# A hybrid decoder step on one core: group seams without VectorE, first tiles ranked in the route stage, sample loads issued during prompt attention

## The chip, the core and the metric

The kernel runs on one core of one Trainium2 chip. The metric is the device time of one execution in microseconds (us), as a median over runs. A profiled execution gives every instruction's start and duration, and the prediction is worked out against that execution. A measurement of this kernel can tell about 0.2% (9 us) from no change.

## What is computed

One layer of a decoder in fp32, for 1024 prompt tokens (8 tiles of 128) and 64 sample tokens (8 sequences of 8 new tokens; they fill tile 8, twice over). Per token:

```
h = x @ w_in                       # gMLP u, v | q, k, v (8 heads x 128) | memory q | gates
A = u * (tril(W_s) @ LN(v) + b_s)  # inside a chunk of 128 positions
B = stick-breaking attention       # prompt: over earlier prompt keys; sample: over 2048 paged keys + new ones
C = softmax attention into 256 memory tokens
x1 = LN(alpha*x + (sum of sigmoid(gate) * branch @ w_br) @ w_out)
y  = LN(alpha*x1 + PEER(x1))       # 8 heads; per head top-16 of 128 + 128 keys, top-16 of the 256 pairs
PEER = sum over 128 chosen experts of softmax share * gelu(u_e . x1) * v_e
```

PEER dominates: each of the 9 tiles gathers 128 expert rows per token (for the sample tile, 64 real tokens). One indirect DMA fetches one row for each of 128 partitions, 128 x 8 KB = 1.05 MB; below this is called a row.

## The kernel before, in words

**Groups and stages.** `build` (L2401) works through three groups of tiles (`GROUPS`, L2392: tiles 0 and 1, 2 to 4, 5 to 8). `front` (L2427) writes out the stages of a group in order: `project` (L287), `local_branches` (L462), `attend_prompt` (L696), for the last group also `attend_sample` (L1330), then `gated_sum` (L956), `mix_and_norm` (L1089) and `route` (L1218), which makes the PEER queries and scores. Stages use TensorE (PE), VectorE (DVE), ScalarE (ACT) and the Sync engine's DMA queue (SP). Behind each stage stands a gate (`Gate.close`, L106): SP, PE, ACT and DVE drain, add 1 to a semaphore, and wait until all four have. At route and project DVE counts itself in at the start (`leave_vector`) and only passes the gate behind.

**Seam.** Behind route's gate SP raises `tile_ready` (L2509) by the group's tiles, clears all the group's semaphores one by one (L2511), and a second gate closes the group. ACT waits in route for its stores of scores before it drains (`s_stored.wait_all`).

**Background.** PEER of finished tiles runs beside the stages of the next group. GpSimd (POOL, `Peer.gather`, L1868) gathers rows into a ring of 8 buffers; a buffer is free when DVE has added its row (`added`). A step is one row: DVE's dot with x1 (L2089), ACT's gelu per pair of rows (L1980), DVE's weighing (L2095) and add to y (L2110) two rows later. `shares` (L2392) says how many steps a stage carries; `Background.steps` spreads them evenly over the stage's places, and ACT and DVE take them between their own instructions. Both issue in order, so a stage's ACT work waits when DVE is behind with dots, and DVE's adds wait for ACT's gelus. A group's background stops at row 96 of the last tile before it (`LATE`, L1770: unit 24 of 32, a unit being 4 rows).

**Rankings.** Ahead of a tile's rows come its ranking (`TopK`, L1641): per head `keys`, per pair of heads `pairs`, then `lookup` twice and `experts`, which gives the row indices, and the softmax `share` and `total`. These 17 parts (`PARTS`, L1768) are laid between the steps of the tile before: over units 1 to 31 (`EARLY_PARTS`) or, where the tile before is the last of its group, over units 24 to 31 (`LATE_PARTS`, L1786), since scores of the next group's first tile do not exist earlier. Scores go from PE over ACT to DRAM, and POOL loads them (`load_score`) once `tile_ready` allows. Only tile 0 is ranked out of SBUF inside its own group's route stage (`ranking = g == 0`): ACT copies each head's two scores into `peer.score` (L1294) and DVE ranks them.

**Tail.** Behind the third group `Peer.rest` (L2192) does the rest: the last 32 rows of tile 4, tiles 5 to 7, and tile 8 with 64 rows. The ring grows to 16 buffers; ACT makes a diagonal matrix of each row's coefficients (L2308) and PE adds the row with it into PSUM (L2295), so DVE only does dots (L2347), weighing and rankings. In tile 8 partitions 0 to 63 take half of a token's experts, partitions 64 to 127 the other half; at the end a DMA brings the upper half down and DVE folds it in (`scalar_close` L2012, `norm` L2113, L2125).

**Loads ahead.** Most stages' first tiles are loaded by SP in the stage before (`ProjectAhead`, `LocalAhead`, `PromptAhead`, `SumAhead`, `MixAhead`, `RouteAhead`). `attend_sample` has none: SP loads the page table, seven constants, the sequence's memory (mk, mv), and then 4 pages of 512 KB at a time of keys and values (two buffers of each), all from the stage's start.

```
parts over units:  EARLY_PARTS, LATE_PARTS = spread(1), spread(LATE)          # L1786
the gate:          eng.drain().then_inc(self.sem, 1); eng.wait_ge(self.sem, self.n)   # L109
the seam:          sp.sem_inc(peer.tile_ready, group["tiles"])                # L2509
                   for s in made: sp.sem_clear(s)                             # L2510
```

## Time and profile before

| | us |
|---|---|
| median of 3 runs | 4526.39 |
| the runs | 4517.98 to 4527.51 |
| the profiled execution, its own time | 4542.1 |
| its span, first to last instruction | 4540.4 |
| busy in the span: PE, DVE, POOL, ACT | 3303.4, 3000.3, 1345.3, 1106.0 |
| DMA | 1577.65 MB, 347 GB/s over the span |

Busy times are of engines that work side by side, so none of them is the time; where two engines are both below the span, the waits between them decide. A releaser in square brackets is what ended the idle time before an instruction. Matmul ends are modelled. The DMA share is the mean busy share of the core's 16 DMA engines.

### The profile page before, as it was taken

To read this page: it belongs to the slowest core of one execution; us is meant where nothing else is said; L and a number is where in the kernel's file an instruction comes from. 1 tells how busy PE (TensorE), PEld (TensorE's weight loads), DVE (VectorE), ACT (ScalarE), POOL (GpSimd) and SP (SyncE) were. 2 spreads that over 40 slices of the span, in tenths; PEclk is the share of its full clock that TensorE was granted. 3 is DMA by queue.
4 is the path that set the end of the run, shared out by engine and by line. 5 is a ranking of instruction groups with operands and counts; after the bars stand their busy time and mean duration, and the time that the engine had idled before them with its cause. 6 is when DMAs were issued, how large, how long until landed. Compare 5 with 4: busy or idle time off the path is not lost. (4 is left out here: it accounts for less than half of the span.)

```text
span 4540.4 us, 38559 instructions
## 1 busy us (share of the span) xinstructions
PE 3303.4 (73%) x10704; PEld 1733.2 (38%) x10704; DVE 3000.3 (66%) x5883; ACT 1106.0 (24%) x2190; POOL 1345.3 (30%) x1171
## 2 busy tenths in 40 slices
PE   8979885469977994564554559876667777777776
PEld 7667542345534443442111124333323333333332
DVE  0112688887775888895545549878686766666654
ACT  1220101363311112563433322321111121121111
POOL 0000143232332332222212213333334444444432
PEclk9999997679988995786666669988889899889988
DMA  6434699698997899669999979999989999999988
GB/s 252 157 117 176 247 423 403 239 332 352 397 374 320 333 422 351 235 234 344 419 401 397 400 300 380 383 412 350 354 342 421 421 421 421 421 421 421 421 356 331
DMA packets 312435, 1577.65 MB, mean 347 GB/s; under 512 B 36695, under 2 KB 96267, under 8 KB 155982
## 3 DMA queue, kind: packets, MB, share of 16 engines
q0 software_dynamic: 158144, 1150.37, 62.9%
q1 hardware_dynamic: 123710, 377.41, 21.6%
q10 hardware_dynamic: 30416, 47.98, 2.8%
q8 instruction: 65, 1.06, 0.1%
q14 instruction: 100, 0.82, 0.0%
HBM read 1525.44 MB, written 49.94 MB: 347 GB/s over the span
## 5 line engine op out<-in xcount | busy, mean ns | idle before, releaser
L1896 POOL DMA_INDIRECT peer_row<-in_peer_uv,peer_staged x608 | 766.7, 1261 | 1695.8 <-DVE peer_y L2110 1653.9
L2089 DVE SCALAR_TENSOR_TENSOR peer_row<-peer_row,peer_x 128x1024 f32<-128x1024 f32 x608 | 739.7, 1217 | 129.9 <-DMA peer_row<-in_peer_uv,peer_staged 88.6
L2110 DVE SCALAR_TENSOR_TENSOR peer_y<-peer_row,peer_coef,peer_y 128x1024 f32<-128x1024 f32 x608 | 780.0, 1283 | 11.4 <-DVE peer_coef L2095 0.3
L2295 PE MATMUL tail_y<-peer_row,tail_diag 128*128 128x512 f32 x960 | 472.7, 650 | 187.8 <-ACT tail_diag L2308 187.6
L2295 PE MATMUL tail_y<-tail_row,tail_diag 128*128 128x512 f32 x960 | 469.3, 647 | 142.4 <-ACT tail_diag L2308 142.4
L364 PE MATMUL pr_b<-pr_xT,pr_w 128*128 128x256 f32 (+2 forms) x1152 | 394.3, 506 | 76.4 <-DMA pr_w<-in_w_in 36.4
L2295 PEld LDWEIGHTS tail_y<-peer_row,tail_diag 128*128 128x128 f32 x960 | 194.4, 208 | 464.7 <-issue 266.5
L2260 POOL DMA_INDIRECT tail_row<-in_peer_uv,tail_staged x240 | 272.8, 1137 | 313.9 <-PE tail_y L2295 271.3
L2295 PEld LDWEIGHTS tail_y<-tail_row,tail_diag 128*128 128x128 f32 x960 | 194.2, 207 | 416.7 <-issue 231.0
L2260 POOL DMA_INDIRECT peer_row<-in_peer_uv,tail_staged x232 | 256.8, 1107 | 313.2 <-PE tail_y L2295 256.6
L1004 PE MATMUL gs_gp<-gs_xT,gs_w 128*128 128x384 f32 (+1 forms) x768 | 302.9, 548 | 41.7 <-DMA gs_w<-in_w_gate 19.7
L1980 ACT ACTIVATE peer_coef<-peer_hid 128x2 f32<-128x2 f32 x304 | 61.6, 203 | 1078.6 <-DVE peer_row L2089 1074.1
L364 PEld LDWEIGHTS pr_b<-pr_xT,pr_w 128*128 128x128 f32 x1152 | 226.8, 198 | 242.4 <-issue 140.9
L1023 PE MATMUL gs_bp<-gs_brT,gs_w 128*128 128x256 f32 (+2 forms) x768 | 265.6, 500 | 35.9 <-DMA gs_brT<-scratch_mT 28.3
L1269 PE MATMUL rt_b<-mg_zT,rt_w 128*128 128x256 f32 (+2 forms) x768 | 255.8, 495 | 12.3 <-DVEq L103 6.6
L2347 DVE SCALAR_TENSOR_TENSOR peer_row<-peer_row,tail_x 128x1024 f32<-128x1024 f32 x128 | 156.6, 1225 | 107.6 <-DMA peer_row<-in_peer_uv,tail_staged 107.5
L2347 DVE SCALAR_TENSOR_TENSOR tail_row<-tail_row,tail_x 128x1024 f32<-128x1024 f32 x128 | 156.6, 1224 | 101.2 <-DMA tail_row<-in_peer_uv,tail_staged 101.1
L2347 DVE SCALAR_TENSOR_TENSOR peer_row<-peer_row,peer_x 128x1024 f32<-128x1024 f32 x112 | 136.9, 1223 | 127.4 <-DMA peer_row<-in_peer_uv,tail_staged 103.3
L2308 ACT ACTIVATE tail_diag<-tail_ident,peer_coef 128x128 f32<-128x128 f32 x480 | 153.3, 390 | 276.2 <-DVE peer_coef L2100 273.8
L1004 PEld LDWEIGHTS gs_gp<-gs_xT,gs_w 128*128 128x128 f32 x768 | 147.8, 194 | 190.3 <-issue 126.5
L1023 PEld LDWEIGHTS gs_bp<-gs_brT,gs_w 128*128 128x128 f32 x768 | 149.4, 196 | 144.5 <-issue 94.9
L2320 ACT ACTIVATE peer_coef<-peer_hid 128x4 f32<-128x4 f32 x120 | 24.6, 205 | 732.8 <-DVE peer_row L2347 378.7
(228 smaller groups left out, 4376.7 us busy)
## 6 DMA issues: line engine op xcount, KB each, us to landing
sa_kc<-in_cache_k SPq DMA_DIRECT2D x128, 512.0 KB, 14.6
sa_vc<-in_cache_v SPq DMA_DIRECT2D x128, 512.0 KB, 14.4
pr_w<-in_w_in SPq DMA_DIRECT2D x27, 2048.0 KB, 11.9
rt_w<-in_w_q SPq DMA_DIRECT2D x24, 1024.0 KB, 9.3
gs_w<-in_w_gate SPq DMA_DIRECT2D x24, 1024.0 KB, 10.5
peer_row<-in_w_gate SPq DMA_DIRECT2D x12, 1024.0 KB, 6.6
gs_w<-in_w_br SPq DMA_DIRECT2D x24, 512.0 KB, 6.0
gs_w<-in_w_br SPq DMA_DIRECT2D x12, 1024.0 KB, 8.8
```

The source lines that it names most:

```text
L364: last = pe.matmul(out, lhsT(k), rhs(k), start=k == 0, stop=k == KD - 1)
L1004: last = pe.matmul(gate_ps[j % 2][:, 0:n], wbuf[u % 3][:, k, mf * P:(mf + 1) * P], own.xT[:, k, c0:c0 + n], start=k == 0, stop=k == KD - 1)
L1023: last = pe.matmul(branch_ps[j % 2][:, 0:n], wbuf[ub % 3][:, k, mf * P:(mf + 1) * P], brT[:, KOFF[b] + k, c0:c0 + n], start=k == 0, stop=k ...
L1269: last = pe.matmul(bank[j % 4][:, 0:n], wbuf[u % 3][:, k, b * P:(b + 1) * P], xT[:, k, c0:c0 + n], start=k == 0, stop=k == KD - 1)
L1896: pool.indirect_dma_start(out=self.row[b][:], out_offset=None, in_=dr["peer_uv"], in_offset=bass.IndirectOffsetOnAxis(ap=self.staged[place ...
L1980: act.activation(self.coef[:, c], self.hid[:, c], ACT.Gelu_apprx_tanh).then_inc(self.gelued, 1)
L2089: v.scalar_tensor_tensor(out=self.row[b][:, 0:D], in0=self.row[b][:, 0:D], scalar=1.0, in1=self.x1[:], op0=ALU.mult, op1=ALU.mult, accum_o ...
L2110: v.scalar_tensor_tensor(out=self.y[:], in0=self.row[b][:, D:2 * D], scalar=self.coef[:, col:col + 1], in1=self.y[:], op0=ALU.mult, op1=AL ...
L2260: pool.indirect_dma_start(out=row[at % self.RING][:], out_offset=None, in_=dr["peer_uv"], in_offset=bass.IndirectOffsetOnAxis(ap=staged[ha ...
L2295: done = pe.matmul(part[:], diag[r % (2 * ROWS)][:], row[place(j, k)][:, D + hf * 512:D + (hf + 1) * 512], start=j == start and k == 0, st ...
L2308: act.activation(diag[r % (2 * ROWS)][:], ident[:], ACT.Copy, scale=self.coef[:, ROWS * j + k:ROWS * j + k + 1]).then_inc(diaged, 1)
L2347: v.scalar_tensor_tensor(out=u, in0=u, scalar=1.0, in1=self.x1_of(n)[:], op0=ALU.mult, op1=ALU.mult, accum_out=self.hid[:, col:col + 1]).t ...
```

## The change

- **Seam.** Behind route only SP, PE and ACT meet, on a semaphore of their own (`close_without_vector`); DVE runs on. The second gate is gone; behind the third group there is no gate at all. Semaphores are kept by stage and used again by the next group; SP clears a stage's behind that stage's gate. SP, not ACT, waits for route's stores of scores.
- **Rankings.** The first tile of every group (0, 2, 5) is ranked in its own route stage, head by head, between the places. Its scores are neither stored nor loaded; `LATE_PARTS` holds only lookup, experts, share and total. POOL no longer waits for `tile_ready` at row 96 of tile 1; in the tail it waits behind the first 8 rows.
- **Shares.** As in the diff.
- **Last tile.** Two 64 x 64 identities, one above the other, take the place of the identity, so PE's product adds both halves into 64 rows; the DMA and the fold are gone.
- **Sample.** `SampleAhead` loads table, constants, first memory and first key and value chunk in `attend_prompt`, behind its last head's load. In the loop the next sequence's memory is loaded once this one's is used.

```diff
@@ class Gate
+    def close_without_vector(self, block):
+        self.n_without_vector += 3
+        def meet(eng):
+            eng.drain().then_inc(self.sem_without_vector, 1)
+            eng.wait_ge(self.sem_without_vector, self.n_without_vector)
+        block.sync(meet)
+        block.tensor(meet)
+        block.scalar(meet)
@@ class Semaphores
+    def clear(self, block, *stages):
+        @block.sync
+        def _(sp):
+            for stage in stages:
+                for s in self.of[stage].values():
+                    sp.sem_clear(s)
@@ def route
-        ranking = g == 0
-        ranked = bg.peer.score if ranking else None
+        ranked, base = bg.peer.score, PH * g
...
             if following:
                 following.load(sp)
+            for slot in range(2):
+                sp.wait_ge(s_stored.sems[slot], 16 * len(range(2 - slot, tiles, 2)))
...
-                if ranking and u and b == 0 and c == NC - 1:
+                if u and b == 0 and c == NC - 1:
                     first_scores(u - 1)
...
+                if u == 0 and g:
+                    act.wait_ge(bg.peer.picked, bg.peer.KSTEP * tile0)
...
-                if ranking and u and b == 1 and c == NC - 1:
+                if u and b == 1 and c == NC - 1:
                     first_keep(u - 1)
...
-            s_stored.wait_all(act)
...
             for i in range(places):
                 bg.vector(v, "route", i, places)
-            if ranking:
-                bg.rank(v)
+                u = (i - 1) // per_unit - 1 if i <= len(jobs) else 7
+                if i % per_unit == 0 and 0 <= u < 7 or i == len(jobs) + 1:
+                    bg.rank(v, tile0, u)
@@ class SampleAhead
+    def load(self, sp):
+        dr, c0 = self.dr, PT * P
+        sp.dma_start(self.table[:], dr["table"]).then_inc(self.table_loaded, 16)
+        sp.wait_ge(self.table_loaded, 16)
+        self.load_keys(sp, 0, 0)
+        self.load_memory(sp, 0)
...
+            sp.dma_start(dst, src).then_inc(self.const_loaded, 16)
+        self.load_values(sp, 0, 0)
@@ def attend_sample
+            own.load_keys(sp, 0, 1)
+            own.load_values(sp, 0, 1)
...
+            with sp.Fori(0, NSEQ - 1) as i:
+                acts.wait(sp, i, "mout")
+                apart(sp, dr["unwaited"])
+                own.load_memory(sp, i + 1)
                 for c in range(NCH):
...
+                    refill(i, c)
@@
-EARLY_PARTS, LATE_PARTS = spread(1), spread(LATE)
+EARLY_PARTS, LATE_PARTS = spread(1, PARTS), spread(LATE, PARTS[RANKED:])
@@ class Peer
+    def rank(self, v, tile, h):
+        if h == 0:
+            if tile == 0:
+                self.open(v)
+            self.pick = TopK(self, v, tile)
+        for _ in self.pick.parts([("keys", h)] + [("pairs", h - 1)] * (h % 2)):
+            pass
...
-        act.dma_start(self.out[0:NEW, :], self.y[NEW:P, :]).then_inc(self.brought, 16)
...
-            v.wait_ge(self.brought, 16)
-            v.tensor_tensor(self.y[0:NEW], self.y[0:NEW], self.out[0:NEW], op=ALU.add).then_inc(self.folded, 1)
-            v.wait_ge(self.folded, 1)
@@ def rest
-                    if s == 1:
-                        pool.wait_ge(self.tile_ready, self.n_tiles)
-                        next_scores(first)
...
             first_rows()
+            pool.wait_ge(self.tile_ready, self.n_tiles)
...
-                            done = pe.matmul(part[:], diag[r % (2 * ROWS)][:],
+                            rows = self.tokens_of(n)
+                            done = pe.matmul(part[rows], diag[r % (2 * ROWS)][:, rows],
...
-                    act.activation(diag[r % (2 * ROWS)][:], ident[:], ACT.Copy,
+                    rows = self.tokens_of(n)
+                    act.activation(diag[r % (2 * ROWS)][:, rows], (halves if n == last else ident)[:], ACT.Copy,
@@ GROUPS
-    dict(tiles=3, shares=dict(project=68, local=23, prompt=34, sum=62, mix=18, route=27)),
-    dict(tiles=4, shares=dict(project=74, local=27, prompt=38, sample=84, sum=95, mix=25, route=47)),
+    dict(tiles=3, shares=dict(project=68, local=23, prompt=35, sum=62, mix=18, route=24)),
+    dict(tiles=4, shares=dict(project=83, local=27, prompt=38, sample=84, sum=94, mix=24, route=37)),
@@ def front
             gate.close(block, vector_left=True)
+            sems.clear(block, "project", *(["merge"] if g else []))
...
-            gate.leave_vector(block)
             route(nc, block, sem("merge"), dr, bg, g, tile0, tiles, chunks, zT, route_own, project_following)
-            gate.close(block, vector_left=True)
+            if project_following:
+                gate.close_without_vector(block)
@@ def build
-                            sp.sem_inc(peer.tile_ready, group["tiles"])
-                            for s in made:
-                                sp.sem_clear(s)
-
-                        gate.close(block)
+                        sp.sem_inc(peer.tile_ready, group["tiles"])
```

## Rows read from the trace of the kernel before

**Rows 1.** The page: DMA busy in tenths over 40 equal slices.
```profile
DMA  6434699698997899669999979999989999999988
```

**Rows 2.** Stages (windows): window, length, PE, PEld, DVE, ACT, POOL busy (instructions), PEclk, DMA share, GB/s.
```profile
498.50:504.80 6.30, 0.00 (x0) 0.00 (x0) 4.87 (x17) 0.04 (x1) 0.00 (x0) 0.50 0.01 3
...
1327.20:1429.60 102.40, 96.32 (x352) 60.59 (x352) 59.17 (x84) 15.21 (x34) 23.32 (x20) 0.97 0.78 310
...
1434.10:1733.40 299.30, 255.10 (x576) 111.91 (x576) 257.69 (x577) 32.23 (x80) 100.35 (x86) 0.92 0.96 385
...
1864.80:2066.30 201.50, 131.99 (x696) 102.16 (x696) 191.11 (x278) 135.41 (x226) 51.88 (x40) 0.84 0.67 233
2066.30:2671.60 605.30, 301.97 (x2056) 106.29 (x2056) 311.26 (x610) 223.50 (x331) 125.29 (x92) 0.66 0.97 389
...
3120.30:3260.90 140.60, 129.13 (x384) 65.98 (x384) 100.48 (x143) 20.35 (x45) 48.43 (x42) 0.95 0.94 375
...
3266.70:3390.00 123.30, 70.87 (x144) 29.59 (x144) 109.47 (x323) 17.72 (x50) 49.96 (x49) 0.79 0.84 333
...
3720.00:4050.00 330.00, 252.77 (x512) 104.09 (x512) 219.12 (x512) 55.11 (x168) 146.19 (x134) 0.90 1.01 421
```

**Rows 3.** The chain that ended last: start, duration, what (norms of tiles 4 and 5; the end).
```profile
3392.82 1.24 DVE peer_out L914
...
3720.78 1.24 DVE peer_out L914
...
4527.50 2.86 DMA peer_out<-peer_y
...
4530.45 1.23 DVE peer_y L2125
```

**Rows 4.** First seam (timeline): start, duration, engine, line, [idle before, releaser].
```profile
505.00 0.23 DVE L1721 TENSOR_SCALAR peer_half<-peer_topi 128x128 uint32<-128x128 uint32 x1 [0.56 <-DVEq L103]
...
505.07 7.15 PE L364 MATMUL pr_b<-pr_xT,pr_w 128*128 128x384 f32 x14 [11.80 <-DVEq L103]
```

**Rows 5.** Second seam and start of the third group (timeline).
```profile
1430.28 0.56 POOL L1876 DMA_DIRECT2D peer_score<-scratch_scores  x1 [36.94 <-SPq L2509]
...
1434.09 1.38 SPq L350 DMA_DIRECT2D pr_w<-in_w_in  x2
...
1440.19 1.23 DVE L2089 SCALAR_TENSOR_TENSOR peer_row<-peer_row,peer_x 128x1024 f32<-128x1024 f32 x1 [23.00 <-DMA peer_row<-in_peer_uv,peer_staged]
...
1446.61 3.78 PE L364 MATMUL pr_b<-pr_xT,pr_w 128*128 128x512 f32 x4 [22.27 <-DMA pr_w<-in_w_in]
```

**Rows 6.** SP's last load in prompt attention; PE's first product of the sample stage (timeline).
```profile
1999.82 0.43 SPq L692 DMA_DIRECT2D at_vh<-out_v  x1
...
2079.62 3.62 PE L1451 MATMUL sa_m<-sa_mk,sa_qmpad 128*32 128x256 f32 x8 [16.20 <-DMA sa_mv<-in_mem_v]
```

**Rows 7.** The tail begins (timeline).
```profile
3261.28 0.56 POOL L2228 DMA_DIRECT2D peer_score<-scratch_scores  x1 [22.19 <-SPq L2509]
```

**Rows 8.** Windows, instructions on `peer_score` alone: tile 0's ranking; the tail's start.
```profile
428.00:505.00 77.00, 42.26 (x196) 3.03 (x8) 0.00 (x0) 0.92 0.35 131
3266.70:3390.00 123.30, 58.71 (x218) 0.00 (x0) 0.56 (x1) 0.79 0.84 333
```

**Rows 9.** Groups by line and shape, whole span: a step's two long DVE instructions.
```profile
L2110 DVE SCALAR_TENSOR_TENSOR peer_y<-peer_row,peer_coef,peer_y 128x1024 f32<-128x1024 f32 x608 | 780.0, 1283 | 11.4 <-DVE peer_coef L2095 0.3
...
L2089 DVE SCALAR_TENSOR_TENSOR peer_row<-peer_row,peer_x 128x1024 f32<-128x1024 f32 x608 | 739.7, 1217 | 129.9 <-DMA peer_row<-in_peer_uv,peer_staged 88.6 <-DMA peer_x<-scratch_x 21.8 <-ACTq L109 17.6
```

**Rows 10.** Groups by shape: route's 16 query jobs on PE, third and second group.
```profile
L1269 PE MATMUL rt_b<-mg_zT,rt_w 128*128 128x512 f32 x256 | 112.1, 601 | 5.7 <-DVEq L109 5.7
...
L1269 PE MATMUL rt_b<-mg_zT,rt_w 128*128 128x384 f32 x256 | 85.4, 498 | 5.5 <-DVEq L103 5.5
```

**Rows 11.** One line of the program: count, duration min/median/max, first and last start.
```profile
L364 PE MATMUL pr_b<-pr_w,pr_xT x432: 592/592/697, 99.2 to 1713.1; 128*128 128x512 f32 x144
```

**Rows 12.** Window at the sample stage's start.
```profile
2066.30:2090.00 23.70, 7.47 (x19) 2.78 (x19) 2.12 (x13) 2.65 (x5) 0.00 (x0) 0.57 0.90 307
```

More of the change, by code:

```diff
@@ L118, in close, with __init__, stage, sem @@
         block.vector(pass_by if vector_left else meet)
+class Semaphores:
+    def __init__(self, nc, own):
+        self.nc, self.own, self.of = nc, own, {}
+    def stage(self, stage):
+        kept = self.of.setdefault(stage, {})
+        taken = set()
+        def sem(label):
+            assert label not in taken
+            taken.add(label)
+            if label not in kept:
+                kept[label] = self.own.enter_context(self.nc.semaphore(f"{stage}_{label}"))
+            return kept[label]
+        return sem
+    def clear(self, block, *stages):
[4 more added lines that the diff above has]
+                    sp.sem_clear(s)
 class Store:
@@ L1303, in _ @@
                 bg.scalar(act, "route", j + 1, places)
-                if ranking and u and b == 1 and c == NC - 1:
+                if u and b == 1 and c == NC - 1:
                     first_keep(u - 1)
-            done = 0
-            if ranking:
-                first_keep(7)
-                bg.open(act)
-                done = 1
-            for n in range(done, tiles):
+            first_keep(7)
+            bg.open(act)
+            bg.scalar(act, "route", 1 + len(jobs), places)
+            for n in range(1, tiles):
                 s_stored.wait_free(act, n % 2)
@@ L1336, in attend_sample @@
+def attend_sample(nc, block, sem, dr, bg, own):
     HH = 2
@@ L1442, in _ @@
+            for c in range(NCH - 2):
+                refill(NSEQ - 1, c)
         @block.tensor
@@ L1806, in __init__ @@
         self.dr, self.n_tiles, self.late, self.tail = dr, n_tiles, late, max(late)
+        self.firsts = [0] + [n + 1 for n in late]
         self.lng = ph.sb("lng", [P, D])
@@ L2141, in vector_step @@
         if k == 0:
-            if following and j == 0:
+            if following and j == 0 and n not in self.late:
                 self.pick = TopK(self, v, n + 1)
```

254 lines of the change are left out of this document (128 added, 126 removed).

## The prediction

> **What bounds the kernel now.** I read the DMA line of the page first: nine tenths or more in most slices once the background runs, with a dip around slices 16 and 17 [rows 1]. Then one window per stage, to see which are short of DMA and which of compute [rows 2]. In the tail DMA moves 421 GB/s while DVE is busy 219 of 330 us, and the norms of tiles 4 and 5 lie 328 us apart, 2.56 us for each of 128 rows [rows 3]: the tail is bound by the transfer of rows. Four stretches are not: the second group's route (DMA 0.78, PE 96 of 102 us), the third group's prompt attention (0.67, 233 GB/s), the seams (PE at nothing), and the tail's start, where DVE is busy 109.5 of 123.3 us and DMA at 0.84 [rows 2]. A gain has to come from these or from bytes that are no longer moved. Third come the timelines of both seams, of the sample stage's start and of the tail's start [rows 4 to 7].
>
> **The change part by part.** The terms are taken against the profiled execution, 4542.1 us (span 4540.4); it lies 15.7 over the median of 4526.4, and the sum is carried over to the median.
>
> *First seam.* PE stands 11.8 us ahead of the second group. But DVE ranks tile 0 until just before that: it goes on to the lookups at 505.00 after a gap of 0.56 [rows 4], and the first background rows hang on these, so they come half a microsecond sooner. PE gains up to the window's 6.3 [rows 2]. I take -2, ends 0 and -6.
>
> *Clears.* The second seam runs from POOL's load at 1430.28, released by SP's `tile_ready`, to SP's first weights at 1434.09 [rows 5]: 3.8 us for one group's clears. They do not vanish; they stand behind the other gates, on SP, ahead of the next stage's loads. Where first tiles were loaded a stage earlier, that covers them; the three sums and the first local stage begin with a load from SP. A quarter of 3.8 at four places: +3.5, ends 0 and three times 3.8, 11.4.
>
> *Ranking in the second group's route.* Tile 0's ranking is 42.3 us of DVE work [rows 8]; with the idle share of the tail's start, 123.3 for 109.5 [rows 2], 48. A step's two long instructions take DVE 1.22 and 1.28 us [rows 9]; in this stage 24 steps came to 59.2, 2.47 each. With 23 steps (229 remain, 206 are taken before) DVE needs 57 plus 42 to 48, so 99 to 105 of the stage's 102. PE's 16 jobs take 85.4 [rows 10], and the 16 small score products between the jobs replace those that stood behind them. A head can be ranked once ACT has kept its scores, the first after four jobs, 22 us in; from there DVE has no pause. ACT, in order, waits at its places for dots, and so for rankings ahead of them; the last tile's evacuation stands behind that. 22 + seven heads 42 + 14 steps of 2.6 = 100, evacuations and store 11: 111 for 102. I take +9; ends -6 (PE paces it, one stored tile less) and +20 (a pause of ACT at each head). ACT's new wait on `picked` is for a ranking done a tile earlier and holds nobody.
>
> *Second seam and third group's projection.* POOL stood 37 us at row 96 of tile 1, then loaded scores and rows beside SP's weights; DVE's first row came after 23 us of idling, PE's first weights after 22.3 [rows 5]. After the change the ring is full beforehand and the 2 MB of weights come almost alone: PE should start 9 us behind the gate instead of 17. DVE loses the ranking of tile 2 (42) and gets 9 steps more (22): 258 - 42 + 22 = 238 of 299 [rows 2], no bound. PE goes from 1446.6 [rows 5] to 1713 [rows 11], 267, and 6 to store: 282 for the 303.8 from gate to gate, -22; I take -21. Ends 0 and -25. DMA's share of 0.96 speaks against it; but POOL's count is 86 rows now [rows 2] and would be 83, since eight lie in the ring at either end.
>
> *Sample loads.* Table, constants, memory and first chunks are 6 MB, at the stage's 389 GB/s [rows 2] 15.4 us. In its first 23.7 us it moves only 307 GB/s [rows 12], 5 us of slack, and PE's first product waits 16.2 for memory [rows 6]. So some 20 us leave the stage. The loads go out behind the last head's at 1999.82 [rows 6], 66 us ahead of the stage, where a third of DMA is free (9 MB); without that cover prompt attention would grow by up to 15. I take -17, ends -5 and -25. SP's wait for the memory output now stands ahead of the refills; they wait for later products of PE anyway, so nothing behind it is delayed.
>
> *Third group's route.* PE's jobs take 112.1 [rows 10]; DVE was at 100.5 of 140.6. Steps fall from 41 to 34 (six, now three, of the shares fall past the limit), so DVE gets 84 + 42 to 48 = 126 to 132, plus 11 idle before the first head. +6; ends -6 and +20. The wait for stores moves from ACT to SP; behind it on SP stands only `tile_ready`, as before.
>
> *Tail's start.* From `tile_ready`, seen at POOL's load at 3261.28 [rows 7], to tile 4's norm at 3392.82 [rows 3] are 131.5 us. Without the ranking DVE has 109.5 - 42 = 67 there (of the 58.7 on `peer_score` [rows 8] the lookups stay), so DMA paces it: 32 rows of 2.56 = 82 (the last 32 of tile 4 and 8 of tile 5, less 8 in the ring), first landing 4, last add to that line 4.4: 90.5. -41; ends -25 (POOL late) and -45. What is late next: nothing on DVE, since `experts` comes at unit 26 instead of 29 and tile 5's rows follow without a gap.
> The Trainium skill (DMA: Bandwidth & Descriptors, "Where 436 GB/s comes from") says that between HBM and SBUF the HBM side, about 358 GB/s per core, is the limit. By that figure a row would take an estimated 2.93 us and this term would be -29; the tail's 421 GB/s [rows 2] disagrees, and I go by the row.
>
> *The end.* The DMA of 2.86 us at 4527.50 and the fold up to 4531.7 go [rows 3]: -4.2, nothing beside them. PE's products for 64 output rows still stream 512 columns and keep their price; less would be hidden by the rows.
>
> *Shares elsewhere.* One step more in the second group's prompt attention, one less each in the third's sum and mix: +2.5 - 1.5 = +1, ends -5 and +3. Two tiles' scores are neither stored nor loaded, 4 MB; that is inside the terms above.
>
> Sum: -2 + 3.5 + 9 - 21 - 17 + 6 - 41 - 4.2 + 1 = -65.7. Against 4542.1 that is 4476, against the median 4461.
>
> **The rivals.**
> *Rankings become the bound of both routes* (their ends of +20, and half the projection's gain): -65.7 + 25 + 10 = -31, 4496. For it: DVE's sum passes PE's in the second group. Against: the steps there were cut.
> *Slower:* every ranking stops ACT in the route, ACT stops PE, and a stage becomes PE plus ranking, 50 each for the +15 of the sum: -65.7 - 15 + 100 = +19, 4546. It decides once both routes together grow by over 81, 40 each. Against: PE has three more banks, 21 us of jobs in the third group, and one head's ranking is 5 to 6.
> *The bytes are only moved:* DMA bounds the projection, where 9 steps cost 9 x 2.5 = 22, and the sample loads slow prompt attention by 15: -65.7 + 37 = -29, 4498. For it: shares of 0.96 [rows 2]. Against: POOL's count, and the 0.67.
> *More:* the routes keep PE's pace (-15) and projection and first seam reach their ends (-4, -4): -89, 4438.
> That the sample loads do not come ahead would need SP to reach them after 2066; from 1999.82 it has nothing else to do, so this gets no chance.
>
> **How the numbers follow.** Forecast 0.55, its own range 4440 to 4482; rankings as bound 0.13, bytes only moved 0.12, more 0.15, slower 0.05. From 4425 to 4497 lie the forecast, most of the larger gain and half of the two smaller ones, about 0.8. A measurement can tell 0.2%, 9 us; every case but the slower one gains more, and I take 0.03 off them for mixtures that cancel: faster 0.92, same 0.03, slower 0.05.
>
> **What would show it.** Right: ranking lines on DVE in the second and third route and none in the tail's first units; tile 4's norm about 91 us behind the last `tile_ready`; PE's first sample product within 5 us of its stage; POOL without its 37 us; routes of 105 to 115 and 140 to 152 us. Wrong: PE waiting for ACT through the routes, the third prompt attention over 210 us, or a projection still at 299.

## The result, and the profile after

The changed kernel takes **4501.4 us** (4495.3 to 4504.3, four runs) where the kernel before takes 4527.0 beside it: ratio **0.9943**, interval 0.9922 to 0.9964. Run again with other experiments it took 4498.5, ratio 0.9937 (0.9925 to 0.9949). That is 26 to 32 us faster. 4461 was forecast, and the range ended at 4497, so the result lies just outside it. The profiled execution took 4504.3 us, with a span of 4502.6; against the profiled one of before (4542.1) that is 37.8 less. Sums by stage below are against that pair; the two profiled executions of before lie 7 and 16 over their medians and those of after within 3 of theirs, so 12 of the 37.8 belong to the pair and not to the medians. Why stays unexplained.

The first view is again one window per stage of the changed kernel, columns as in [rows 2]: the second group's route, the third group's projection, its prompt attention, the sample stage, the third route, the tail's start, the middle of the tail.
```profile
1325.20:1442.20 117.00, 97.25 (x352) 61.88 (x352) 96.40 (x276) 15.89 (x40) 24.65 (x24) 0.94 0.76 290
1442.20:1728.60 286.40, 250.00 (x576) 110.30 (x576) 243.63 (x427) 34.35 (x84) 119.08 (x92) 0.94 1.01 412
1858.00:2060.60 202.60, 130.01 (x696) 98.13 (x696) 188.93 (x263) 136.81 (x228) 54.71 (x41) 0.84 0.75 268
2060.60:2663.90 603.30, 302.74 (x2056) 108.59 (x2056) 312.93 (x625) 222.00 (x329) 122.52 (x92) 0.67 0.95 379
3104.00:3265.30 161.30, 133.12 (x384) 69.11 (x384) 138.51 (x334) 20.19 (x47) 45.72 (x41) 0.90 0.77 297
3265.30:3355.00 89.70, 70.49 (x144) 29.23 (x144) 54.86 (x107) 17.04 (x50) 49.41 (x45) 0.87 1.01 420
3690.00:4020.00 330.00, 249.65 (x514) 103.17 (x515) 219.06 (x520) 55.43 (x171) 148.62 (x134) 0.92 1.01 421
```
Beside [rows 2] the reader sees the trade. The projection and the tail's start now run DMA at 1.01, where they had 0.96 and 0.84; both routes have got longer (117.0 for 102.4, 161.3 for 140.6), with DVE busier and DMA emptier (0.77 for 0.94 in the third). Prompt attention took the loads ahead with its length almost unchanged (202.6 for 201.5), and the sample stage, which was to lose 17, lost 2.

The chain of waits of the changed kernel: the norms of tiles 4 and 5, and the end.
```profile
3358.96 1.24 DVE peer_out L962
...
3686.51 1.24 DVE peer_out L962
...
4496.73 1.24 DVE peer_out L962
...
4497.99 1.22 DVE peer_out L964
```
From `tile_ready` (3265.3) to tile 4's norm it is 93.7 us now, 131.5 before [rows 3, 7]. Tile 5 takes 327.6, for 328.0 before. The DMA and the fold ahead of the last norm are gone.

In the sample stage PE's first product stood 13.3 us behind the gate, at 2079.62 [rows 6]. Two timelines of the changed kernel, PE's and SP's, with the gate at 2060.6:
```profile
2062.13 3.62 PE L1535 MATMUL sa_m<-sa_mk,sa_qmpad 128*32 128x256 f32 x8 [5.59 <-DVE sa_qmpad L1624]
...
2028.14 0.34 SPq L1429 DMA_DIRECT2D sa_vc<-in_cache_v  x1
2062.29 1.49 SPq L1429 DMA_DIRECT2D sa_kc<-in_cache_k  x2
```
The loads did come ahead, and PE starts 11.8 us sooner; by the end of the stage that lead is gone. So two questions were left for the chip: what lengthened the routes, and where the lead in the sample stage went.

### The profile page after: what moved, and what is told of

Its sections match the earlier page's. It is cut to its first block and busy times, and to the rows that moved or that the text cites. A ratio compares the mean times of both kernels' runs of the same rounds, so it can differ in the third digit from the quotient of the medians.

```text
span 4502.6 us, 38516 instructions
## 1 busy us (share of the span) xinstructions
PE 3299.1 (73%) x10704; PEld 1720.1 (38%) x10704; DVE 3003.2 (67%) x5882; ACT 1104.4 (25%) x2201; POOL 1360.8 (30%) x1169
## 5 line engine op out<-in xcount | busy, mean ns | idle before, releaser
L2378 PE MATMUL tail_y<-peer_row,tail_diag 128*128 128x512 f32 (+1 forms) x960 | 475.1, 652 | 169.4 <-ACT tail_diag L2392 169.4
L2378 PE MATMUL tail_y<-tail_row,tail_diag 128*128 128x512 f32 (+1 forms) x960 | 464.1, 641 | 133.1 <-ACT tail_diag L2392 133.1
L2339 POOL DMA_INDIRECT peer_row<-in_peer_uv,tail_staged x232 | 267.6, 1154 | 319.2 <-PE tail_y L2378 261.0
L2378 PEld LDWEIGHTS tail_y<-peer_row,tail_diag 128*128 128x128 f32 (+1 forms) x960 | 187.2, 200 | 456.2 <-issue 263.9
L2378 PEld LDWEIGHTS tail_y<-tail_row,tail_diag 128*128 128x128 f32 (+1 forms) x960 | 185.2, 197 | 411.1 <-issue 234.4
L2057 ACT ACTIVATE peer_coef<-peer_hid 128x2 f32<-128x2 f32 x304 | 61.8, 203 | 1055.0 <-DVE peer_row L2175 1047.4
L2431 DVE SCALAR_TENSOR_TENSOR peer_row<-peer_row,tail_x 128x1024 f32<-128x1024 f32 x128 | 156.6, 1225 | 113.3 <-DMA peer_row<-in_peer_uv,tail_staged 113.2
L2431 DVE SCALAR_TENSOR_TENSOR tail_row<-tail_row,peer_x 128x1024 f32<-128x1024 f32 x112 | 136.5, 1223 | 95.4 <-DMA tail_row<-in_peer_uv,tail_staged 95.3
```

The costliest lines, as they stand in the source:

```text
L2057: act.activation(self.coef[:, c], self.hid[:, c], ACT.Gelu_apprx_tanh).then_inc(self.gelued, 1)
L2339: pool.indirect_dma_start(out=row[at % self.RING][:], out_offset=None, in_=dr["peer_uv"], in_offset=bass.IndirectOffsetOnAxis(ap=staged[ha ...
L2378: done = pe.matmul(part[rows], diag[r % (2 * ROWS)][:, rows], row[place(j, k)][:, D + hf * 512:D + (hf + 1) * 512], start=j == start and k ...
L2431: v.scalar_tensor_tensor(out=u, in0=u, scalar=1.0, in1=self.x1_of(n)[:], op0=ALU.mult, op1=ALU.mult, accum_out=self.hid[:, col:col + 1]).t ...
```

## The experiments

Each kernel is the changed one with the edit shown, in its main lines where `...` stands; ratios are to the kernel before, beside it. Stage lengths come from one profiled execution each. The sample stage, which is the same code in seven of these profiles, came out at 593 to 603 there (mean 597.6); the third route, the same code in eight, within 2 us of 161.

**What the third route's ranking costs: tile 5 back in the tail.**
```diff
-        self.firsts = [0] + [n + 1 for n in late]
+        self.firsts = [0] + [n + 1 for n in late if n != 4]
...
-            for n in range(1, tiles):
+            for n in range(1 if ranking else 0, tiles):
```
(`ranking` is false for the third group; the scores are stored, loaded behind `tile_ready` and ranked from unit 24 on, as before.)

> Tile 5's scores are stored and ranked at the tail's start, as in the kernel before; the other rankings stay in the routes, and the route keeps its 34 steps. My theory, the ranking in the third group's route was not hidden behind PE but stands for some 20 us behind the last query job: that route falls from 161 to 135 to 141, the tail's start grows by about 40, and the kernel is 18 to 24 slower than the changed one. Rival, the route grew for another reason (the tail's start, the wait for stores, the clock): the route stays above 155 and the kernel is 35 to 45 slower.

It took 4507.6 us, ratio 0.9952 (0.9939 to 0.9966). Its windows, the third route and the tail's start:
```profile
3095.10:3233.90 138.80, 126.49 (x384) 63.64 (x384) 86.25 (x123) 19.55 (x41) 42.45 (x37) 0.97 0.87 328
...
3234.00:3356.80 122.80, 72.03 (x142) 30.27 (x143) 104.68 (x311) 16.22 (x48) 53.09 (x50) 0.77 0.84 336
```
The route falls by 22.5 to 138.8, back to PE's pace; the tail (from `tile_ready` to the end) grows by 34.6, to 1272.0. So the move of tile 5's ranking buys 34.6 and costs 22.5. The route's growth comes and goes with the ranking; the rival falls. By the stages that makes this kernel 12 slower than the changed one, by the ratios 4 to 7; I had expected 18 to 24, with a dearer tail.

**Is it DVE's sum of work?** I took 14 rows out of the third route, then only moved rows to earlier places.
```diff
-    dict(tiles=4, shares=dict(project=83, local=27, prompt=38, sample=84, sum=94, mix=24, route=37)),
+    dict(tiles=4, shares=dict(project=83, local=27, prompt=38, sample=84, sum=94, mix=24, route=20)),
```


> 14 of the 34 background rows of the third group's route are left to the tail's start, where each takes 2.56 us: +36 there. My theory, DVE's work (ranking and rows one after another) stands behind PE's last job and sets the end of that route: it falls by 14 times 2.5, but not below PE's pace of about 140 (that of the kernel with the late tile 5), so to 140 and by some 21; the kernel is about 15 slower. Rival, each ranking stops ACT and PE in turn, or the store of the last scores sets the end: the route falls by less than 10, and the kernel is 26 to 36 slower.

4527.0 us, ratio 0.9995 (0.9986 to 1.0004). The third route:
```profile
3098.80:3251.20 152.40, 127.67 (x384) 64.92 (x384) 103.74 (x285) 19.34 (x43) 29.05 (x26) 0.93 0.57 217
```
DVE has 35 us less to do and idles for 49 of 152, and the route is only 8.9 shorter. My theory that DVE's sum of work sets the end falls. The 14 rows cost 37 in the tail, 2.7 each, so the kernel is 26 to 28 slower, as the rival had it.
```diff
+    FIRST_PLACES = 4
...
+        if stage == "route":
+            early, first = self.early, self.FIRST_PLACES
+            if i < first:
+                return (i + 1) * early // first - i * early // first
+            i, places, n = i - first, places - first, n - early
         return (i + 1) * n // places - i * n // places
...
+    dict(tiles=3, shares=dict(project=68, local=23, prompt=35, sum=62, mix=18, route=24, early=7)),
+    dict(tiles=4, shares=dict(project=83, local=27, prompt=38, sample=84, sum=94, mix=24, route=34, early=12)),
```
The share of 34 leaves the number of rows as it is in the changed kernel, where three of the 37 fall past the limit.

> The routes' background rows are spread otherwise, and nothing else: 7 of 24 and 12 of 34 fall on the places before the first head can be ranked, in place of 4 or 5 and 6 or 7. My theory, DVE idles there for some 10 us in each route and then has no pause until the end: the second group's route falls from 120 by 3 to 8, the third's from 161 to 162 by 8 to 14, the kernel by 11 to 20. Rival, the rows of these places come no sooner than POOL's gathers land, or ACT's order, not DVE's idle time, sets the end: both routes stay within 3.

4490.3 us, ratio 0.9916 (0.9901 to 0.9931). The third route went to 148.8, 12.5 less; the second to 113.2, 3.8 less; the tail gave 7 back. Both routes are where the theory had them; the kernel, 8 to 11 under the changed one, is at the lower end of its 11 to 20 or short of it. But a second reading explains the routes as well: fewer rows stand at the late places.

**What the late places do.** The timeline of ACT at the end of the third route of the changed kernel showed it (start, duration, engine, line, what, idle before and releaser):
```profile
3213.25 0.60 ACT L1352 ACTIVATE rt_queries<-rt_b 128x512 f32<-128x512 f32 x1 [4.00 <-PE rt_b L1318]
3222.71 0.20 ACT L2057 ACTIVATE peer_coef<-peer_hid 128x2 f32<-128x2 f32 x1 [8.86 <-DVE peer_row L2175]
3222.82 0.58 ACT L1352 ACTIVATE rt_queries<-rt_b 128x512 f32<-128x512 f32 x1
...
3230.91 0.20 ACT L2057 ACTIVATE peer_coef<-peer_hid 128x2 f32<-128x2 f32 x1 [5.63 <-DVE peer_row L2175]
3231.02 1.92 ACT L1364 ACTIVATE rt_st<-rt_score 128x1024 f32<-128x1024 f32 x2
...
3244.84 0.20 ACT L2057 ACTIVATE peer_coef<-peer_hid 128x2 f32<-128x2 f32 x1 [11.90 <-DVE peer_row L2175]
3244.95 1.92 ACT L1364 ACTIVATE rt_st<-rt_score 128x1024 f32<-128x1024 f32 x2
...
3249.72 0.20 ACT L2057 ACTIVATE peer_coef<-peer_hid 128x2 f32<-128x2 f32 x1 [2.85 <-DVE peer_row L2175]
```
Each evacuation (L1364), and before that the last queries' (L1352), starts 0.1 us behind a background row's gelu (L2057), which waited for DVE's product. DVE stands in the ranking of a head meanwhile. Over that route the waits of ACT read, before and after (total, times, longest):
```profile
ACT peer_coef L1980 <- DVE peer_row L2089: 11.6, 6, 4.2
```
```profile
ACT peer_coef L2057 <- DVE peer_row L2175: 51.0, 11, 11.9
```
So ACT lost 51 us where it had lost 11.6. Whether that sets the end is told by taking the rows out of the last places and leaving their number as it is.
```diff
+        if stage == "route":
+            places = 17
+            if i >= places:
+                return 0
...
-    dict(tiles=4, shares=dict(project=83, local=27, prompt=38, sample=84, sum=94, mix=24, route=37)),
+    dict(tiles=4, shares=dict(project=83, local=27, prompt=38, sample=84, sum=94, mix=24, route=34)),
```


> The changed kernel, with the routes' background rows spread evenly over the first 17 places and none over the last three or four, where ACT evacuates the other tiles' scores; the number of rows stays 24 and 34. Theory E, the end of a route is ACT's: in order, it waits at each place for the products of a row, which stand on DVE behind the ranking of heads, and the evacuation and store of the last scores stand behind that; without rows in the last places ACT evacuates as soon as PE has the scores, the third route falls from 161 to 140 to 150 and the second from 120 to 108 to 115, though DVE's work is the same; kernel 5 to 15 less. Theory D, DVE's sum of work sets the end (the rows then only crowd the earlier places): both routes within 4 of 120 and 161.

4486.3 us, ratio 0.9908 (0.9891 to 0.9924). The third route:
```profile
3095.40:3244.10 148.70, 130.08 (x384) 66.12 (x384) 130.08 (x328) 19.97 (x47) 42.51 (x38) 0.92 0.80 314
```
With the same rows and the same ranking the third route is 12.6 shorter. But ACT's waits for rows have not gone; their total is larger than the 51.0 above:
```profile
ACT peer_coef L2061 <- DVE peer_row L2179: 68.3, 12, 13.0
```
So the total is no measure of what they cost. What counts is what stands behind the last of them: the route ends when the last store of scores has landed. ACT issues it 149.0 us into the route in the changed kernel and 142.9 us into it here:
```profile
3252.96 0.34 ACTq L174 DMA_DIRECT2D scratch_scores<-rt_st  x1
```
```profile
3238.31 0.34 ACTq L174 DMA_DIRECT2D scratch_scores<-rt_st  x1
```
That is 6.1 us of the 12.6. The other 6.5 are the store's own: this 1 MB took 10.4 us in the changed kernel (10.3 to 10.8 in the eight profiles with its third route), and 3.9 here as in the kernel before. The chains of waits of the changed kernel and of the one before have it:
```profile
3252.96 10.39 DMA scratch_scores<-rt_st
```
```profile
3256.69 3.87 DMA scratch_scores<-rt_st
```
From issue to landing the windows of the changed kernel and of this one read:
```profile
3252.90:3263.40 10.50, 0.00 (x0) 0.00 (x0) 10.36 (x16) 0.03 (x1) 3.19 (x2) 0.70 0.98 367
```
```profile
3238.30:3242.20 3.90, 0.00 (x0) 0.00 (x0) 3.72 (x10) 0.00 (x0) 0.68 (x1) 0.50 0.66 269
```
In the changed kernel POOL gathers five rows from 3246.8 to 3257.6, into buffers that DVE has just freed; here it gathers one, at 3241.5. So the late rows go with two delays, one in ACT's order and one of the store. The second was not tried alone, but it shows by itself with 14 rows fewer: there the last store left ACT 9.4 us sooner than in the changed kernel and still took 10.7. Against the kernel before, where ACT issued the last store 136.5 us into the route, 12.5 of the route's growth lie ahead of that store and 6.5 in it. Theory E holds for the first part; the second none of the theories had.

The second route stayed at 117.3, where E had 108 to 115: there its forecast fails. The waits for rows in that route, in the changed kernel and in this one:
```profile
ACT peer_coef L2057 <- DVE peer_row L2175: 49.8, 10, 12.0
```
```profile
ACT peer_coef L2061 <- DVE peer_row L2179: 54.1, 8, 12.1
```
They were moved and not removed. The longest now stands right ahead of the copies of the last two heads' scores, and ACT issues the last store 113.1 us into the route instead of 108.9; it lands in 3.9 instead of 6.6. DVE has hardly a pause there from the second third on (17.9 to 18.6 of each 20 us from 1365 to 1425 in the changed kernel), but it has hardly one in the third route either (17.4 to 19.3 from 3140 on). Whether DVE's work or ACT's order sets the end of the second route stays open; rows moved into its first 20 us helped (113.2).

The tail took 6 of the third route's gain back, since in the 20 us behind `tile_ready` DVE is now busy throughout; the two windows are those of the changed kernel and of this one:
```profile
3265.30:3285.30 20.00, 11.38 (x20) 4.76 (x21) 15.14 (x20) 2.97 (x10) 12.37 (x11) 0.69 1.02 419
```
```profile
3244.10:3264.10 20.00, 9.11 (x16) 3.75 (x16) 20.00 (x20) 1.49 (x5) 16.54 (x11) 0.63 0.91 350
```
Part of DVE's work is now behind the point where the stores are done. By the stages that leaves 7 of the 12.6; that the kernel lies 12 to 15 under the changed one was not measured side by side.

**The second group: tile 2 ranked in the third group's projection again.**
```diff
-        self.firsts = [0] + [n + 1 for n in late]
+        self.firsts = [0] + [n + 1 for n in late if n != 1]
...
-            if late and n == self.tail:
+            if late:
                 with pool.Fori(start, late_from) as i:
                     both_halves(pool, n, i)
-                return
+                if n == self.tail:
+                    return
+                load_score(pool, n + 1)
+                start = late_from
```


> Tile 2's scores are stored and ranked in the third group's projection, with POOL's wait for them, as before; the seam without a wait for DVE stays, as do the shares. Theory, the ranking is paid once wherever DVE or DMA is the bound: the second group's route falls from 117 by 12 to 18, the third group's projection grows by 17 to 22, and the kernel is 2 to 8 slower than the changed one. Rival, the early ranking itself lost time: the projection grows by less than 10, and the kernel is faster by 5 or more.

4527.9 us, ratio 0.9995 (0.9986 to 1.0004), 29 over the changed kernel beside it. The second route and the projection:
```profile
1324.70:1427.30 102.60, 96.48 (x352) 60.69 (x352) 56.61 (x80) 15.45 (x34) 22.17 (x19) 0.97 0.77 299
1427.30:1758.50 331.20, 259.43 (x576) 112.34 (x576) 280.57 (x622) 32.82 (x84) 116.48 (x97) 0.89 0.94 374
```
The route is 14.4 shorter than the changed kernel's, the projection 44.8 longer. Both theories fall: the ranking isn't paid once wherever it stands. With the ranking POOL's wait for `tile_ready` came back, too:
```profile
POOL peer_score L1969 <- SPq L2604: 31.8, 1, 31.8
```
So in a projection that also takes 83 rows, the ranking and this stop cost 45 together, which are not separated; in the route the ranking costs 14 to 15. Without this move the whole change shows no gain (0.9995). That the nine rows more that the shares put into that projection are the reason is argued, not tried.

**The sample stage.** Four kernels, two edits: where the first loads stand, and where SP's refill loop turns.
```diff
-                attend_prompt(nc, block, sem("prompt"), dr, bg, g, tile0, prompt_tiles, prompt_own, sample_own, first)
+                attend_prompt(nc, block, sem("prompt"), dr, bg, g, tile0, prompt_tiles, prompt_own, None, first)
...
+            own.load(sp)
             own.load_keys(sp, 0, 1)
```


> Only the sample loads go back to the start of their stage; all else is the changed kernel (4501 us, sample stage 603.3, first product of PE 1.5 us behind its gate). Theory A, the stage is bound by the bytes it moves: 6 MB come back into it, the stage grows by 15 to 20 and the kernel by about 15. Theory B, the new order of the refill loop on SP (memory ahead of the second pair of chunks, the loop's turn at the end of a sequence) eats the gain: this kernel keeps that order, so it also grows by 12 to 20. Theory C, the stage is paced by its chain of dependent products, evacuations and scans, and the loads at its start only shift a wait: PE's first product comes 10 to 13 us later, but the stage and the kernel stay within 4 us.

```diff
+            for c in range(2):
+                refill(0, c)
             with sp.Fori(0, NSEQ - 1) as i:
...
                 own.load_memory(sp, i + 1)
-                for c in range(NCH):
+                for c in range(2, NCH):
                     refill(i, c)
-            for c in range(NCH - 2):
-                refill(NSEQ - 1, c)
+                for c in range(NCH - 2):
+                    refill(i + 1, c)
```


> The changed kernel with the refill loop of the sample stage turned by two chunks, so that the memory of the next sequence is asked for between the second and the third refill of a sequence, as in the kernel before; the loads ahead stay. Theory B: the 11 us that sequences 2 to 5 gave back come again, the stage falls from 603 to about 590, the kernel by 10 to 13. Theories A and C: the order of the same bytes is worth nothing, stage and kernel within 4 us.

> Loads at the start of the sample stage, and the refill loop turned as in the kernel before: the sample stage of before, rebuilt in the changed kernel. Theories A and B together: the stage comes out at 605 as before, some 12 less than with the new loop (617.7) and some 11 to 12 more than with the loads ahead and the loop of before (593.8): the loads are worth 12 to 17 and the new loop takes back 5 to 12. If the 617.7 was scatter: 605 to 618 and no difference to it beyond 6.

Loads at the stage's start with the new loop: 4516.4 us, ratio 0.9968 (0.9954 to 0.9982). Loads ahead with the loop as before: 4495.0, 0.9918 (0.9905 to 0.9932). Loads at the start with the loop as before: 4505.1, 0.9951 (0.9937 to 0.9965). Their sample stages in that order, one window of each kernel:
```profile
2058.90:2676.60 617.70, 290.99 (x2056) 104.63 (x2056) 313.45 (x625) 222.00 (x329) 123.27 (x92) 0.68 0.95 380
```
```profile
2063.10:2656.90 593.80, 290.16 (x2056) 103.52 (x2056) 313.37 (x625) 221.99 (x329) 123.39 (x92) 0.69 0.96 385
```
```profile
2063.80:2672.70 608.90, 295.27 (x2056) 104.68 (x2056) 313.45 (x625) 222.01 (x329) 122.31 (x92) 0.68 0.97 386
```
With the loads ahead, the loop as before gave 587.7 to 594.7 in four profiles (mean 592.1), the new loop 593 to 603 (597.6); without, 608.9 and 617.7. So the loads ahead are worth 17 to 20 by the stages and 10 to 18 by the kernels' medians (theory A; theory C, that they are worth nothing, falls), and the new loop takes 5 to 9 back (theory B). The clearest pair for the loop comes below: with the rows moved forward in both, 4490.3 with the new loop and 4478.6 with the loop as before were measured side by side, and their intervals do not meet. The two kernels without loads ahead ask for the constants behind keys and memory, where the kernel before asked for them first; measured against its own 605.3 and 604.3 the loads ahead are worth 12.7.

How the loop does it is seen in SP's timeline at the turn from one sequence to the next, in the changed kernel and in the one with the loop as before:
```profile
2220.20 3.75 SPq L1429 DMA_DIRECT2D sa_vc<-in_cache_v  x4
2224.86 0.34 SPq L1418 DMA_DIRECT2D sa_mk<-in_mem_k  x1
2225.28 0.38 SPq L1420 DMA_DIRECT2D sa_mv<-in_mem_v  x1
2229.13 3.83 SPq L1429 DMA_DIRECT2D sa_kc<-in_cache_k  x4
```
```profile
2219.65 3.69 SPq L1429 DMA_DIRECT2D sa_vc<-in_cache_v  x4
2226.67 3.87 SPq L1429 DMA_DIRECT2D sa_kc<-in_cache_k  x4
```
The changed kernel asks for 1 MB of memory, wanted a sequence later, ahead of the keys that PE wants next, and for those 8.9 us behind the value pages where the loop as before asks after 7.0. Whether the order of the bytes or the turn of the loop counts was tried by moving the memory load alone:
```diff
             with sp.Fori(0, NSEQ - 1) as i:
+                for c in range(2):
+                    refill(i, c)
                 acts.wait(sp, i, "mout")
                 apart(sp, dr["unwaited"])
                 own.load_memory(sp, i + 1)
-                for c in range(NCH):
+                for c in range(2, NCH):
                     refill(i, c)
```


> The changed kernel with the memory load of the next sequence moved behind the second refill, where it stood before, while the loop still turns at a sequence's end. If theory B is right and its cause is that 1 MB of memory is put ahead of the keys that PE wants next: the sample stage as with the loop as before, about 594, the kernel 5 to 9 faster than the changed one beside it. If the cause is the turn of the loop (SP's branch and its waits at a sequence's end): no gain, within 3. If the order is worth nothing: the same.

4492.1 us, ratio 0.9914 (0.9898 to 0.993), 6 under the changed kernel beside it, as expected of the bytes' order, though 6 is less than a measurement can tell; and its profiled sample stage is 599.1, as expected of the turn, though that profile is of its slowest run (4500.5). Which of the two it is stays open.

**What a row costs in the sample stage.**
```diff
-    dict(tiles=4, shares=dict(project=83, local=27, prompt=38, sample=84, sum=94, mix=24, route=37)),
+    dict(tiles=4, shares=dict(project=83, local=27, prompt=38, sample=60, sum=94, mix=24, route=34)),
```


> 24 of the 84 background rows of the sample stage are taken out of it (share 60, the route held at its 34), so they are caught up at the tail's start, where a row takes about 2.56 us: +61 there. Theory A, the stage is bound by transfer: it falls by about as much, 24 times 2.5 to 2.7, 60 to 65, and the kernel stays within 8 us. Theory C, a chain of its own work paces the stage and the rows ride along: it falls by 0 to 25, and the kernel is 35 to 60 slower. Between them: a row costs there what part of it the chain does not cover.

4508.4 us, ratio 0.9944 (0.993 to 0.9957). Sample stage and sum:
```profile
2068.30:2593.70 525.40, 302.43 (x2056) 107.85 (x2056) 247.83 (x492) 187.70 (x293) 77.60 (x66) 0.67 0.97 387
2593.70:2940.80 347.10, 285.11 (x640) 124.55 (x640) 289.10 (x475) 94.14 (x125) 117.08 (x101) 0.91 0.91 360
```
24 rows fewer take 72 from the stage (597.6 to 525.4); 16 come back in the sum, whose share is unchanged (331 to 347), and 64 in the tail, so the kernel takes what the changed one takes (theory A had it within 8). The later stages work on earlier rows of tiles 3 and 4, and the parts of the next ranking that hang on these rows moved with them. Per row that leaves 72 less 16, over 24, 2.3 us: theory A, and the stage moves 387 GB/s where it moved 379. So even with PE's and ACT's chain in it, that stage pays for the rows it gathers. That it pays for their bytes alone is not shown, since DVE's and ACT's steps of these rows went with them.

**Scatter, and the versions that beat both.**

> The kernel before once more, to see which of its stages scatter: its first profile took 4542 where its median is 4526 to 4530. The sample stage (605.3), the third group's sum (337.9) and its local stage (131.4) are those that I take to have been long by chance: together 8 to 14 less here. If they come out the same, the changed kernel gained there for a reason.

> The changed kernel once more, beside the three others of this batch: 4495 to 4505 us; its sample stage tells how far that stage scatters (603.3 in the first profile, 597.2 in that of the kernel with the late tile 5, whose sample stage is the same code).

The kernel before again: 4536.5, its sample stage 604.3, the third group's sum 0.8 and its local stage 0.3 shorter than in the first profile. Twice the same length speaks against chance. The changed kernel again: 4498.5, its sample stage 598.3.

> The refill loop of the sample stage as before and the rows of the routes moved forward, together: if both gains are real and lie in stages of their own they add up, 4.5 to 8 and 11 to 20, and the kernel comes to 4472 to 4485, 16 to 27 under the changed one. If either falls, to the other alone.

> Loop of the sample stage as before, the routes' rows moved forward (7 and 12 before the first head can be ranked) and none in the last places. Theory E: third route 136 to 145 (151 with rows in the last places), second 108 to 113 (117), of which the tail gives a part back, since its constants are loaded by SP only behind the last store; kernel 4468 to 4478. Theory D: routes as with the rows moved forward alone, 151 and 117, kernel 4476 to 4483.

> As the kernel before it, and ACT keeps a head's scores ahead of the background row of the same place. Theory E: DVE can rank a head up to one row's wait sooner, the routes fall by another 0 to 4 each; theory D: nothing, or a row later, within 2.

Loop as before and rows moved forward: 4478.6 us, ratio 0.9885 (0.987 to 0.99). No rows in the last places either: 4477.4, 0.9887 (0.987 to 0.9903); its routes are 141.6, within theory E's range, and 114.5, over it. In that third route ACT issues the last store at 135.8 and it lands in 3.9, so both delays of the late rows are gone. ACT keeping a head's scores ahead of the row of the same place:
```diff
-                bg.scalar(act, "route", j + 1, places)
                 if u and b == 1 and c == NC - 1:
                     first_keep(u - 1)
+                bg.scalar(act, "route", j + 1, places)
```
4474.2, 0.9886 (0.9869 to 0.9902). Its third route:
```profile
3083.70:3226.50 142.80, 129.40 (x384) 65.72 (x384) 130.45 (x328) 20.59 (x47) 42.15 (x38) 0.94 0.84 328
```
The three can't be told apart by their ratios, though the third route is 8 shorter in the last two than in the first (150.2). All three lie 20 to 27 us under the changed kernel, with which they were not run side by side, and 49 to 52 under the one before, with which they were. So the third route's 8 us do not show in the kernel's time, and the last reordering is worth nothing that shows.

## Why the prediction was wrong, and where right

The steps stand here against the two profiled executions: -65.7 was forecast in sum and -37.8 found, so 28 too much (by the medians, to which the sum was carried over unchanged, 40).

For the projection, the changed kernel's first product on PE and the line that ends with the start of the last:
```profile
1453.14 7.09 PE L412 MATMUL pr_b<-pr_xT,pr_w 128*128 128x512 f32 x10 [20.11 <-DMA pr_w<-in_w_in]
```
```profile
L412 PE MATMUL pr_b<-pr_w,pr_xT x432: 592/592/697, 98.9 to 1702.5; 128*128 128x512 f32 x144
```

- *First seam and clears*, +1.5 together: up to the second group's route the kernel gained 2.0. The clears, put at 3.5, show nowhere.
- *Ranking in the second group's route*, +9: **+14.6**. Inside its end of +20. The step named ACT's waits and DVE without a pause; the sum "100, evacuations and store 11" was 6 too short, and what sets the end there stays open.
- *Second seam and projection*, -21: -17.4. Near in size, by two errors that nearly cancel. PE begins 10.9 us behind the gate (9 was forecast, 17 stood before). Its run, to the end of its last product (1702.5 and 0.6), is 250 and not the 267 that was taken over, and from there to the gate it is 25.5 and not 6. The step "267, and 6 to store: 282" misread the kernel before, too, where the end took 19.7; ACT waits at that end for a background row ahead of each evacuation, up to 6.0 us in the changed kernel. "POOL's count is 86 rows now" counted all of POOL's instructions: 78 of these fetch rows, and 83 do after the change. The tile-2 experiment shows that with the ranking and POOL's stop the stage would be at 331.
- *Sample loads*, -17: **-2.0** in this pair of profiles, -7 against the mean of seven. The failed step is "SP's wait for the memory output now stands ahead of the refills; they wait for later products of PE anyway, so nothing behind it is delayed". The loads ahead gave 12.7 against the kernel before (17 to 20 against its rebuilt forms), and the new loop took 5 to 9 back; whether by SP's order of the bytes or by the loop's turn stays open. Another 5.7 are this profile's distance from the mean of seven. That prompt attention covers them was right (+1.1).
- *Third group's route*, +6: **+20.4**. The failed step is the sum "84 + 42 to 48 = 126 to 132, plus 11 idle", which weighs DVE's work against PE's. What counts is ACT in order: an evacuation behind a gelu behind a row behind a ranking; with it the last store left 12.5 us later. I had written this mechanism down for the second group and did not carry it over to the third; taking away 14 rows and taking the rows out of the last places show it. A second step put a term at nothing: "The wait for stores moves from ACT to SP; behind it on SP stands only `tile_ready`, as before". The last store, now beside rows that are gathered, took 10.4 us instead of 3.9, 6.5 more. The end of +20, "a pause of ACT at each head", was met, a third of it by this store and so by luck.
- *Tail's start*, -41: -37.9 (93.7 us for the forecast 90.5). *The end*, -4.2: -3.9. Right; in the tail's start a DMA share of 1.01 at 420 GB/s shows that transfer paces it. The rule of the Trainium skill that was weighed there (DMA: Bandwidth & Descriptors, "Where 436 GB/s comes from") fares as before: the measured 421 is over its 358.
- *Shares elsewhere*, +1: -9.5, of which the third group's sum and mix are -8.6. I had counted rows alone, and two of them at 1.5 together. A row carries parts of the next tile's ranking, and nine rows done earlier move those out of the sum. That this is the cause is argued; the 16 us by which the sum grew when 24 rows moved the other way speak for it.

The three misses of the routes and the sample loads come to 35 and those of the projection and the tail's start to 7; the shares pay 10 of it back and the first seam with the clears 3.5. The rival "the bytes are only moved", with its 4498, came nearest to the time, by luck: its sign, DMA at 1.01 in the projection, was seen, but neither of its prices, since the projection still lost 17.4 and prompt attention grew by 1.1. "Rankings become the bound of both routes" follows with 4496. Its +20 for each route stands beside +14.6 and +20.4, while the half of the projection's gain that it gave up was not lost. Its cause was half right, since in the third route it is not the ranking that fills DVE but what it keeps waiting. The rival "slower" has the right mechanism for the third route at a price far too high: 50 each, where 20 was measured.

## What to carry to other kernels

Before work is put on an engine that "has room", follow its queue: an instruction of another engine that waits in order for something behind the new work brings its own later work to a stop, so the idle share of the busy engine is no measure. Where rows of background work are spread evenly, the places ahead of the first ranking and those that hold the last evacuations should be treated apart; in the third route that gave back, by the stages, three fifths of what the move had cost (20 of growth became 1, and 7 in the tail). Where a stage ends with a store, look at what is transferred beside it: here the same 1 MB took 3.9 or 10.4 us. When a loop is turned to make room for loads ahead, compare the order in which the queue asks for what is wanted next, and measure the turn by itself.

## What was not expected of the hardware

The same 42 us of DVE work, with the waits that come with its place, had a price between 14 and 45: 14 to 15 in the second route, 22.5 in the third, 34.6 at the tail's start, 45 in the projection, there with POOL's stop of 31.8. A store of 1 MB took 10.4 us beside rows at 367 GB/s in all, and 3.9 us at 269 GB/s with one row issued beside it. And a stage at 379 GB/s, under the 421 of the tail, with PE and ACT in a chain of dependent steps, still answered to rows: 2.3 us for each row of 1 MB taken out of it.
